# Weight conversions of a hybrid decoder layer: marked by values that nothing rewrites and issued from the first k tile on, with the first loads reordered and the prologue's PSUM banks given out as they free

## The edit

1. The last 16 conversions of the marked ones were marked by mT0 to mT7 (the gated merge of chunk 0, a buffer that the second norm writes again). They are now marked by gm0_0 to gm0_7, names that the same operation writes and that nothing else uses.
2. Four conversions are issued at the first k tile (mark kf0), and two instead of one at each of the four q tiles of chunk 0; the later ones move up in the list accordingly.
3. The four loads of the recurrence's gate weights (w_rg_a, w_rg_i) move from behind the first conversions to the start; so do the GpSimd memsets that precede them. The load of the mask rows (c_E to scr_k) and the bounce of the bias row (scr_w, hk) move behind them; hk and Js get another place in SBUF, and the four matmuls that flip the bias table move from before the first k tile to behind the first v tile.
4. PSUM: the prologue's banks also come from the scheduler, out of banks 2, 3, 5, 6 and 7; banks 2 and 3 go to the scores once the prologue ends. Attention of chunk 0 has one bank for its values instead of two. The squares of chunk 0's first norm are summed by VectorE alone.

```diff
-        self.pool = (5, 6, 7)
+        self.pool = (2, 3, 5, 6, 7)
+        self.early = (2, 3)
+        self.glimit = 1000
...
                         if ready and i in first:
-                            fb_ = [b for b in users if not left[b]]
+                            fb_ = [b for b in users if not left[b] and (first[i] < self.glimit or b not in self.early)]
...
-        dma('gpsimd', Js, cJ_d, 'c1c', [], ['Js'])
+        dma('gpsimd', Js, cJ_d, 'c1c', [], ['PT2'])
...
-        dma('gpsimd', scr_k[:, 64:80, :], cE_d, 'c4', [], ['kE'])
...
-        dma('gpsimd', scr_w, wrow[0:8, :], 'c2', ['wrow'], ['scr_w'])
-        dma('gpsimd', hk, bass.AP(scr_w.tensor, 0, [[1, 128], [384, 8], [1, 256]]), 'c3', ['scr_w'], ['hk'])
+        op('gpsimd', 'memset', [], ['wbda'], ap=wbda.rearrange("p a b -> p (a b)"), constant=0.0)
+        op('gpsimd', 'memset', [], ['wbdi'], ap=wbdi.rearrange("p a b -> p (a b)"), constant=0.0)
...
+        for wsrc, wdst, nm in ((wrga_d, wbda, 'wbda'), (wrgi_d, wbdi, 'wbdi')):
+            v = wsrc.rearrange("(t two) d e -> two d t e", two=2)
+            dma('gpsimd', wdst[0:64, :, 0:64], v[0], nm, [nm], [nm])
+            dma('gpsimd', wdst[64:128, :, 64:128], v[1], nm + 'x', [nm], [nm + 'x'])
+        dma('gpsimd', scr_w, wrow[0:8, :], 'c2', ['wrow'], ['scr_w'])
+        dma('gpsimd', scr_k[:, 64:80, :], cE_d, 'c4', ['wrow'], ['kE'])
...
-        pvset = [(4, 5)]
+        pvset = [(4,)]
...
-                op('gpsimd' if m % 2 else 'vector', 'tensor_tensor', ['nacc%d' % (m % 2), dk], ...
+                op('gpsimd' if m % 2 and not alone else 'vector', 'tensor_tensor', ['nacc%d' % (m % 2), dk], ...
...
-            op('vector', 'tensor_scalar', ['B%d' % bt, 'qkw'], ['kst%d' % tl], ...
+            op('vector', 'tensor_scalar', ['B%d' % bt, 'qkw'], ['kst%d' % tl] + (['kf0'] if c + tl == 0 else []), ...
...
-            op('gpsimd', 'tensor_tensor', ['t1', 't2'], ['mT%d' % m], out=mT[:, m, :], in0=t1, in1=t2, op=ALU.add)
+            op('gpsimd', 'tensor_tensor', ['t1', 't2'], ['mT%d' % m, 'gm%d_%d' % (c, m)], out=mT[:, m, :], in0=t1, in1=t2, op=ALU.add)
...
         for i_ in range(12):
             L[i_][1]()
             if nx:
                 nx.pop(0)[1]()
+            if i_ == 1:
+                dma('gpsimd', hk, bass.AP(scr_w.tensor, 0, [[1, 128], [384, 8], [1, 256]]), 'c3', ['scr_w'], ['PT0', 'PT1'])
+                for _ in range(4):
+                    cast_next('kf0')
             if 4 <= i_ < 8:
                 cast_next('fe0_%d' % (i_ - 4))
+                cast_next('fe0_%d' % (i_ - 4))
+            if i_ == 8:
+                flip()
...
-        for wsrc, wdst, nm in ((wrga_d, wbda, 'wbda'), (wrgi_d, wbdi, 'wbdi')):
-            v = wsrc.rearrange("(t two) d e -> two d t e", two=2)
-            dma('gpsimd', wdst[0:64, :, 0:64], v[0], nm, [nm], [nm])
-            dma('gpsimd', wdst[64:128, :, 64:128], v[1], nm + 'x', [nm], [nm + 'x'])
...
-        gset[0] = None
-        pvset[0] = (4,)
+        P.glimit = dctr[0] + 1
...
                 if j == 0:
-                    G.append((0.01, lambda m=m: (cast_next('mT%d' % m), cast_next('mT%d' % m))))
+                    G.append((0.01, lambda m=m: (cast_next('gm0_%d' % m), cast_next('gm0_%d' % m))))
```

More of the change, by code:

```diff
@@ L110, in _schedule @@
         oldest = 1000
+        late = {i: b for b in self.early for i in users[b][:1]}
+        for b in self.early:
+            users[b] = []
         left = {b: len(set(users[b])) for b in users}
@@ L157, in _schedule @@
                                     st = t
+                        if ready and i in late:
+                            b = late[i]
+                            if oldest < self.glimit or left[b]:
+                                ready = False
+                            else:
+                                st = max([st] + [finish[j] + (0.0 if ops[j][0] == e else LAT) for j in users[b]])
                         if ready and i in first:
-                            fb_ = [b for b in users if not left[b]]
+                            fb_ = [b for b in users if not left[b] and (first[i] < self.glimit or b not in self.early)]
                             if not fb_ or (first[i] != oldest and len(fb_) < 2):
@@ L187, in _schedule @@
                         oldest += 1
+                if i in late:
+                    deps[i].update(users[late[i]])
                 for b in cur.pop(i, ()):
@@ L568, in build_nc @@
         NPT = 4
+        pt0 = (AR.off + 63) // 64 * 64
         PT = [AR.alloc([1024], BF16) for _ in range(NPT)]
+        hk = AR.at(pt0, [8, 256], BF16)
         NG = 6
@@ L576, in build_nc @@
         BT = AR.alloc([NH, 256], BF16)
+        Js = AR.at(pt0 + 4096, [128], BF16)
         hT = AR.alloc([8, CH], BF16)
@@ L635, in build_nc @@
         Gs = AR.alloc([384], F32)
-        Js = AR.alloc([128], BF16)
         wrow = AR.alloc([384], BF16)
-        hk = AR.alloc([8, 256], BF16)
         for i in range(16):
-            P.alias['uT%d' % i] = ['tabx', 'Gs', 'Js', 'wrow', 'hk']
+            P.alias['uT%d' % i] = ['tabx', 'Gs', 'wrow']
         stk = ['stg%d_%d' % (j, pc) for j in range(3) for pc in range(4)]
@@ L698, in build_nc @@
         op('vector', 'memset', [], ['hstate'], ap=hstate, constant=0.0)
-        op('gpsimd', 'memset', [], ['wbda'], ap=wbda.rearrange("p a b -> p (a b)"), constant=0.0)
-        op('gpsimd', 'memset', [], ['wbdi'], ap=wbdi.rearrange("p a b -> p (a b)"), constant=0.0)
+        for wsrc, wdst, nm in ((wrga_d, wbda, 'wbda'), (wrgi_d, wbdi, 'wbdi')):
[4 more added lines that the diff above has]
+        dma('gpsimd', scr_k[:, 64:80, :], cE_d, 'c4', ['wrow'], ['kE'])
         casts = []
@@ L710, in cast_next, with norm_square @@
                 dma('gpsimd', img, src, 'im_' + nm, [mark] if mark else [], ['im_' + nm])
-        gctr = [0]
         dctr = [999]
-        gset = [(0, 1, 2, 3, 4, 5, 6)]
-        pvset = [(4, 5)]
+        pvset = [(4,)]
         def gb():
[L719 to L726, removed]
+            dctr[0] += 1
+            return dctr[0]
+        def norm_square(m, src, skeys, alone=False):
             d_, dk = (nacc[m], 'nacc%d' % m) if m < 2 else (nsq[m % 2], 'nsq%d' % (m % 2))
@@ L729, in norm_square @@
             if m >= 2:
-                op('gpsimd' if m % 2 else 'vector', 'tensor_tensor', ['nacc%d' % (m % 2), dk], ['nacc%d' % (m % 2)], out=nacc[m % 2], in0=nacc[m % 2], in1=d_, op=ALU.add)
+                op('gpsimd' if m % 2 and not alone else 'vector', 'tensor_tensor', ['nacc%d' % (m % 2), dk], ['nacc%d' % (m % 2)], out=nacc[m % 2], in0=nacc[m % 2], in1=d_, op=ALU.add)
         def norm_stat():
@@ L747, in FE_norm @@
             for m in range(8):
-                L.append((0.1, lambda m=m: norm_square(m, xslot(c)[0][:, m, :], xslot(c)[1](m))))
+                L.append((0.1, lambda m=m: norm_square(m, xslot(c)[0][:, m, :], xslot(c)[1](m), c == 0)))
             L.append((2.5, norm_stat))
@@ L787, in FE_k @@
             bt = fnormT(fproj(c, tl, 'qkv1'))
-            op('vector', 'tensor_scalar', ['B%d' % bt, 'qkw'], ['kst%d' % tl], out=kst[:, :, tl * 128:(tl + 1) * 128],
+            op('vector', 'tensor_scalar', ['B%d' % bt, 'qkw'], ['kst%d' % tl] + (['kf0'] if c + tl == 0 else []), out=kst[:, :, tl * 128:(tl + 1) * 128],
                in0=bankb[bt][:, 0:512].rearrange("p (a b) -> p a b", a=4, b=128), scalar1=qkw[:, 0:1], scalar2=None, op0=ALU.mult)
@@ L832, in FE_v @@
             bk = fproj(c, tl, 'qkv2')
-            op('vector' if tl % 2 else 'scalar', 'tensor_copy' if tl % 2 else 'copy', ['B%d' % bk], ['vst%d' % tl, 'vst'] if False else ['vst%d' % tl], out=vst[:, :, tl, 0:64],
+            op('vector' if tl % 2 else 'scalar', 'tensor_copy' if tl % 2 else 'copy', ['B%d' % bk, 'vst'], ['vst%d' % tl], out=vst[:, :, tl, 0:64],
                in_=bankf[bk].rearrange("p (a b) -> p a b", a=8, b=64))
@@ L1113, in build_nc, with flip @@
             conv_stage(j)
[L1114 to L1120, removed]
+        def flip():
+            for g in range(4):
+                bk = gb()
+                op('tensor', 'matmul', ['PT0', 'PT1', 'PT2'], ['B%d' % bk], out=bankf[bk], lhsT=Js, rhs=hk[:, 2 * g:2 * g + 2, :],
+                   start=True, stop=True)
+                op('vector', 'tensor_copy', ['B%d' % bk], ['BT'], out=BT[:, 2 * g:2 * g + 2, :],
+                   in_=bankf[bk].rearrange("p (a b) -> p a b", a=2, b=256))
         nx = FE_norm(1) + [(0.5, lambda: FE_apply(1))]
@@ L1136, in build_nc @@
             op('vector', 'tensor_scalar', ['pvec'], ['hbias'], out=hbias[:, :, jj], in0=pvec[:, :, src], scalar1=0.5, scalar2=None, op0=ALU.mult)
-        for wsrc, wdst, nm in ((wrga_d, wbda, 'wbda'), (wrgi_d, wbdi, 'wbdi')):
-            v = wsrc.rearrange("(t two) d e -> two d t e", two=2)
-            dma('gpsimd', wdst[0:64, :, 0:64], v[0], nm, [nm], [nm])
-            dma('gpsimd', wdst[64:128, :, 64:128], v[1], nm + 'x', [nm], [nm + 'x'])
-        gset[0] = (6, 7, 2, 3)
         al = []
```

## The computation

```python
h = rmsnorm(x, norm1_w)
z = h @ w_in                       # 1024 -> 5632
q, k, v, xr, yr, ga, gr = split(z) # 512 512 512 1024 1024 1024 1024
# A: 8 heads of 64, q and k normalized; each query attends to its own 256-key
#    block (causal) and to the top 3 of the past blocks, by q . mean(k) of a block;
#    a T5 relative bias is added to the scores
o_attn = moba_attention(rmsnorm(q), rmsnorm(k), v, rel_bias)
# B: causal depthwise conv (4 taps), then a gated linear recurrence over the sequence
xr = causal_depthwise_conv(xr, conv_w, conv_b)
o_rnn = rg_lru(xr, w_rg_a, b_rg_a, w_rg_i, b_rg_i, lru_lambda) * gelu(yr)
merged = sigmoid(ga + b0) * (o_attn @ w_proj_attn) + sigmoid(gr + b1) * (o_rnn @ w_proj_rnn)
x = x + merged @ w_out
x = x + square(relu(rmsnorm(x, norm2_w) @ w_ff1)) @ w_ff2
```

## The kernel as it stood

| quantity | value |
|---|---|
| time, median of 3 runs | 3089.02 us |
| the three runs | 3089.02, 2762.88, 3168.62 us |
| the profiled execution | 2771.66 us |
| its span, slowest core (core 2) | 2770.0 us |
| spans of the 8 cores | 2728.0 to 2770.0 us |
| mean granted TensorE clock of the cores | 0.938 to 0.950 |
| TensorE (PE) busy | 2419.6 us, 87% of the span |
| ScalarE (ACT) busy | 1607.9 us, 58% |
| VectorE (DVE) busy | 1124.5 us, 41% |
| GpSimd (POOL) busy | 479.8 us, 17% |
| moved by DMA | 494.90 MB, 179 GB/s mean |
| of it by GpSimd's queue | 32.52 MB, 10.0% of the 16 engines' span |

### Profiler output for the unedited kernel

How to read it: one execution, slowest core, us unless ns; L and a number is a source line. 1 busy time by engine, 2 the same in 40 slices (tenths; PEclk the granted TensorE clock), 3 DMA queues, 4 the chain that set the end, 5 groups by cost and what they waited for, 6 DMA issues and landing times.

```text
span 2770.0 us, 38443 instructions; the slowest of 8 cores (2728.0 to 2770.0 us)
## 1 busy us (share of the span) xinstructions
PE 2419.6 (87%) x11366; PEld 1090.6 (39%) x11366; DVE 1124.5 (41%) x1971; ACT 1607.9 (58%) x2323; POOL 479.8 (17%) x371
## 2 busy tenths in 40 slices
PE   2446883079999999999999999999999999999999
PEld 1122331034444444444444444444444444444333
DVE  3436432043435454454436344444425432533330
ACT  2267641036786577547775578647757665766230
POOL 2122220001121122111121112111212111211210
PEclk9677896589999999999999999999999999999988
DMA  7966999975566656546565656655655565445533
GB/s 209 168 145 107 182 196 202 110 160 181 182 221 197 199 171 227 197 152 210 165 206 194 206 181 207 201 178 186 196 189 165 156 208 179 154 145 182 184 135 113
DMA packets 173755, 494.90 MB, mean 179 GB/s; under 512 B 19325, under 2 KB 82325, under 8 KB 144992
## 3 DMA queue, kind: packets, MB, share of 16 engines
q1 hardware_dynamic: 140800, 459.90, 52.9%
q0 software_dynamic: 32752, 32.52, 10.0%
HBM read 456.96 MB, written 97.52 MB: 200 GB/s over the span
## 4 chain that ended last, share of the span: by engine, by line
PE 80%; another core or an unknown queue 7%; ACT 4%; DMA 4%; issue 2%; DVE 2%; SPq 1%; POOL 1%; DVEq 0%; ACTq 0%; POOLq 0%
PE bank L524 80%; ACT arena L524 3%; DMA arena<-scr_q 2%; DVE arena L524 2%; SPq L530 1%; DMA arena<-w_qkv 1%; POOL arena L524 1%; ACT L524 1%; DMA scr_q<-arena 0%; DMA arena<-scr_o 0%; DMA scr_o<-arena 0%; DMA arena<-w_rg_a 0%; POOL arena L530 0%; DVEq L306 0%
## 5 line engine op out<-in xcount | busy, mean ns | idle before, releaser
L524 PE MATMUL bank<-arena 128*128 128x512 bf16 (+7 forms) x11366 | 2419.6, 374 | 347.3 <-DVE arena L524 193.1
L524 PEld LDWEIGHTS bank<-arena 128*128 128x128 bf16 (+2 forms) x11366 | 1090.6, 99 | 1675.6 <-issue 564.1
L524 ACT ACTIVATE arena<-bank 128x512 f32<-128x512 f32 (+3 forms) x1040 | 796.6, 792 | 611.8 <-PE bank L524 592.9
L524 POOL TENSOR_TENSOR arena<-arena 128x512 bf16<-128x512 f32 (+1 forms) x256 | 317.7, 1243 | 1543.7 <-ACT arena L524 712.3
L524 ACT ACTIVATE arena<-arena 128x512 f32<-128x512 f32 (+2 forms) x722 | 417.4, 599 | 130.4 <-DVE arena L524 94.8
L524 DVE SCALAR_TENSOR_TENSOR arena<-arena 128x512 f32<-128x512 f32 (+2 forms) x385 | 280.3, 754 | 228.4 <-DMA img<-w 113.9
L524 DVE TENSOR_TENSOR arena<-arena 128x512 bf16<-128x512 f32 (+3 forms) x356 | 240.7, 685 | 299.6 <-ACT arena L524 284.3
L524 DVE TENSOR_TENSOR arena<-bank,arena 128x512 bf16<-128x512 f32 (+3 forms) x218 | 138.4, 638 | 477.7 <-PE bank L524 356.3
L524 DVE SCALAR_TENSOR_TENSOR arena<-arena,bank 128x512 f32<-128x512 f32 x256 | 175.1, 684 | 305.0 <-PE bank L524 194.7
L524 ACT ACTIVATE arena<-bank,arena 128x512 f32<-128x512 f32 x256 | 170.4, 687 | 183.5 <-PE bank L524 147.2
L524 POOL TENSOR_SCALAR arena<-arena 128x512 f32<-128x512 f32 x64 | 125.4, 1959 | 566.1 <-ACT arena L524 552.0
(11 more groups left out here) (25 smaller groups left out, 70.0 us busy)
## 6 DMA issues: line engine op xcount, KB each, us to landing
arena<-img SPq DMA_DIRECT2D x128, 1024.0 KB, 5.9
arena<-img_gat SPq DMA_DIRECT2D x64, 896.0 KB, 6.1
arena<-img_rnn SPq DMA_DIRECT2D x32, 1024.0 KB, 6.0
arena<-scr_v SPq DMA_DIRECT2D x128, 256.0 KB, 5.4
arena<-xT SPq DMA_DIRECT2D x15, 2048.0 KB, 9.1
arena<-scr_k SPq DMA_DIRECT2D x128, 160.0 KB, 5.1
img<-w POOLq DMA_DIRECT2D x16, 1024.0 KB, 144.7
arena<-img_o SPq DMA_DIRECT2D x16, 1024.0 KB, 5.5
```

The source lines that it names most:

```text
L524: return getattr(e, meth)(**a_)
```

## Measured

The kernel now needs 2.6% less time.

| | before | changed |
|---|---|---|
| median of all runs | 2926.6 us (4 runs) | 2693.85 us (4 runs) |
| runs that the ratio uses | 2762.88, 2764.18 us | 2688.91, 2691.42, 2696.28 us |
| ratio, 95% interval | 1 | 0.9742 [0.9719, 0.9765] |
| span of the profiled execution | 2770.0 us | 2689.8 us |

In both sets some executions are 7 to 15% longer (before 3089 and 3169 us; changed 2879 us, where cores 0 to 3 show a granted clock of 0.878 to 0.886 and the others 0.946 to 0.955), and the ratio leaves them out. The change made the kernel 2.6% faster, about 71 us of 2764. The forecast was 2662 us, a gain of about 110 us, counted from the 2771.7 us of the profiled execution; the range of 2615 to 2725 us holds the measured time.

What follows compares the result with a forecast made beforehand. From 700 us TensorE was taken as the bound; before that, 572 us of DMA work capped the gain at 128 us. 2771.7 - 110 (hole) - 20 (w_rg loads) + 20 (early conversions) = about 2662 us, range 2615 to 2725.

Steps and rivals of the forecast that it cites:

- the hole: From 454 to 572 us, TensorE works 7.9 of 118 us; without VectorE's wait on mT, 110 us of idle go.
- a bound from DMA work: Up to 700 us the DMA engines do 572 us of work, so the gain is at most 128 us.
- Early issue: Twelve conversions meet the first weight and attention loads, where a scr_q load already takes 25.56 us; charged about 20 us.
- The rest: GpSimd's 63.3 us and TensorE's 33.6 us waits for w_rg_a go; only 20 us credited for the w_rg loads.
- the strongest rival: Earlier conversions stretch first loads and scr_q loads by the hole's size; time stays near 2765 us (within 2%: 0.15).

## Looking back

### Why the prediction was right in kind and wrong in size

**The main cause was named.** In the kernel before, the second norm of chunk 0 could not write its output until weight conversions (DMA transfers from DRAM to DRAM that turn float32 weights into bfloat16 images) had landed, which merely used the name of its output buffer as a mark, to set when they are issued. VectorE stood 113.9 us for it, and from 454 to 572 us TensorE worked 7.9 of 118 us. With the marks alone moved to names that nothing rewrites, and nothing else changed, the kernel took 0.9766 [0.9745, 0.9787] of the time before: 65 us, where the whole change gained 71 (0.9742). That is the main cause of the measured outcome. The other parts of the change nearly cancel: about 40 us gained and 34 lost.

**The failed step: the hole was priced at all of its idle time.** I wrote that the wait goes "whatever the transfers do" and that the first MLP starts at about 454 us, and counted 110 us of idle TensorE as removed. The marks alone brought 65. The wait did go, but the conversions themselves had not been moved. Before, they had the DMA engines to themselves in this hole (GpSimd's queue, which carries them, took 98.8% of the engines from 500 to 520 us); now the work that was set free needs loads at the same time. With the marks alone TensorE got 74.5 us of the hole back and lost 9.9 us in the 128 us behind it. Three 1 MB loads on its chain of waits took 33 to 35 us each, with the DMA engines busy for a share of 1.01 of the stretch, and the conversions went on beyond 660 us, where before they had ended at 583. Leaving out 7 of the 30 conversions from the changed kernel gained another 40 us, 5.7 us for each, and TensorE then worked 110.7 of those 118 us.

I also had a bound from DMA work: before, TensorE had done 1,790 weight loads (one for each matmul) at 700 us, and the DMA engines had by then done work worth 572 us of all of them, so no order gets there before 572 us. No run broke it: the fastest kernel with all conversions (new marks and all else changed, conversions issued at the old points) is there at about 602 us, from 1,652 weight loads at 572 us and 588 more by 700. But a bound is not a forecast: I used it to cap the gain, and then priced the hole as if the DMA engines were free.

**Early issue was charged with 20 us; it cost 34.** With the conversions issued at the old points and all else changed, the kernel gained 105 us instead of 71. There was little idle DMA time to fill: over the first 454 us the DMA engines' busy share was 0.92 with the old issue points and 0.97 in the changed kernel. By the traces the early conversions delay what TensorE needs first: the store of the keys leaves SyncE's queue 18 us later, behind an image load that waits for its conversion, and the first attention matmul starts at 186.0 instead of 154.0 us. The Trainium skill, in DMA: Bandwidth & Descriptors, section Issuing engines are not separate DMA queues, says that transfers started by different engines run on the same 16 DMA engines and interleave. The trace agrees: from 60 to 150 us of the changed kernel GpSimd's queue takes 65.7% of the engines and SyncE's 38.2%, together a little over the whole.

With the old marks still in place, no effect of early issue shows (0.9846 [0.9829, 0.9862] with it, 0.984 [0.977, 0.9911] without). VectorE's wait for conversions was 45.1 us with it and 110.7 us without, which may have paid for the slower front. So the two halves of the conversion change are not two gains that add up: without the mark wait, early issue cost 34 us.

**The rest was credited with 20 us, for the wrong reason; it was worth about 40.** Load order, banks and flip alone gave 0.984, 44 us (25 to 64), and adding them to the marks gave 40 us (65 to 105). I had credited the loads of the recurrence's gate weights (w_rg), because the chain of waits passes there for 62.75 us. Moving those loads alone to the start, beside the new marks, took GpSimd's wait for them from 62.0 to 12.0 us, and at 700 us TensorE was only 9 weight loads further (2,077 against 2,068), worth 2 us. Which other part brings the 40 us stays open.

**The sum, then.** Forecast: 110 + 20 - 20 = 110 us. Measured: 65 + 40 - 34 = 71 us, each part measured on top of the one before it. Each sign was right; the largest term was too large by two thirds. The credit for the rest, 20 us too small, hid a part of that by luck.

**The other side.** I gave as the strongest rival that the earlier conversions stretch attention's loads until the whole gain is lost. That mechanism is real, but smaller: it cost 34 of the 105 us that the kernel gains without early issue. TensorE's wait for scr_q, the queries that attention reads back from DRAM, was 23.3 us before and 90.5 us in the changed kernel, but 33.6 us with the conversions issued at the old points.

### What to carry to other kernels

A dependency that is only there to set the time of an issue should hang on a name that nothing writes again; in a trace, a wait of one engine for a transfer that it doesn't use points to such a mark. When a wait falls away in a stretch where the DMA engines are full, price the gain by what the transfers let through (weight loads done by a fixed time are a good measure), not by the idle time that the wait held. Before a bulk transfer is started earlier, look for idle DMA time there and for what the critical engine needs first: here the engines were already busy for 0.92 of that time, and starting earlier cost 34 us.

### What the hardware showed that was not expected

A small transfer took as long as a large one while the DMA engines were full: the first load of attention's queries, 80 KB, took 32.77 us in the changed kernel. A 1 MB load on the same kernel's chain of waits took about as much (start us, us),

```profile
510.70 32.08 DMA arena<-img_qkv
```

where a 1 MB load of w1 or w2 images took 5.9 us in the median of the whole run. How much of the 32.77 us is due to the early conversions isn't separated: with the old issue points the same load still took 26.25 us.

And the order on a queue counted beside the engines' load: the keys' store went out 18 us later because the image load ahead of it on SyncE's queue waited for its conversion. An instruction that issues a transfer can hold that queue, too: in the changed kernel one store to scr_h kept it for 16.62 us, and attention's next query load was issued right behind it, as the timeline of SyncE's queue shows (start us, us). With the old issue points the same store kept it for 23.48 us, so this does not come from the early issue; why it takes so long stays open.

```profile
435.69 16.62 SPq L543 DMA_DIRECT2D scr_h<-arena  x1
452.57 1.57 SPq L543 DMA_DIRECT2D arena<-scr_q  x1
```
